# Constant products in TensorE's waits at stage borders, with a sigmoid, a wait and a product of rows moved

**Profile.** The page is one execution under the profiler, slowest core; times in us unless marked ns, Lnnn a source line. Parts: engine busy times, 40 slices in busy tenths (PEclk is TensorE's granted clock), DMA queues, the critical chain, the costliest instruction groups (busy, mean ns, idle before and its releaser), DMA issues. The chain is left out here.

```text
span 1803.0 us, 37075 instructions
## 1 busy us (share of the span) xinstructions
PE 1681.8 (93%) x16013; PEld 1132.2 (63%) x16013; DVE 606.9 (34%) x1568; ACT 415.8 (23%) x933; POOL 178.5 (10%) x220
## 2 busy tenths in 40 slices
PE   6999999998999999899999989969999999999892
PEld 3444446997777777644444445547787788787682
DVE  3533331002666666566655322262010011110003
ACT  4000000003666656410100012112121222122122
POOL 1205000000111110000000000001111111111110
PEclk9999999999999999999999999979999999999996
DMA  9873223301001007324443182149999999999985
GB/s 335 258 225 109 88 75 120 98 36 41 29 16 43 31 4 240 122 82 125 134 126 90 25 312 96 59 159 392 346 396 399 396 394 401 400 391 391 390 312 206
DMA packets 155456, 355.74 MB, mean 197 GB/s; under 512 B 15519, under 2 KB 94999, under 8 KB 138875
## 3 DMA queue, kind: packets, MB, share of 16 engines
q1 hardware_dynamic: 128112, 303.14, 45.1%
q0 software_dynamic: 13456, 27.93, 5.8%
q10 hardware_dynamic: 13724, 22.27, 3.5%
HBM read 321.58 MB, written 47.13 MB: 204 GB/s over the span
## 5 line engine op out<-in xcount | busy, mean ns | idle before, releaser
L2412 PE MATMUL psum<-sb_m_xT,sb_m_ring 128*64 128x64 f32 (+1 forms) x4096 | 177.6, 244 | 2.3 <-issue 1.6
L2412 PEld LDWEIGHTS psum<-sb_m_xT,sb_m_ring 128*64 128x64 f32 x4096 | 169.1, 137 | 16.2 <-issue 13.0
L2331 DVE TENSOR_TENSOR sb_m_hT<-psum,sb_m_sg 128x128 f32<-128x128 f32 (+1 forms) x64 | 22.0, 345 | 339.2 <-ACT sb_m_sg L2193 339.2
L2412 PE MATMUL psum<-sb_m_xT,sb_front 128*64 128x64 f32 (+1 forms) x2560 | 110.5, 242 | 9.7 <-issue 4.9
L2193 ACT ACTIVATE sb_m_sg<-psum 128x128 f32<-128x128 f32 (+1 forms) x64 | 20.5, 320 | 423.7 <-PE psum L2412 423.7
L2412 PEld LDWEIGHTS psum<-sb_m_xT,sb_front 128*64 128x64 f32 x2560 | 103.7, 138 | 19.4 <-issue 17.5
L1702 PE MATMUL psum<-sb_w_o_sb,sb_mT 128*128 128x512 f32 x256 | 114.4, 601 | 0.0
L717 PE MATMUL psum<-sb_vD,sb_room 128*128 128x512 f32 x240 | 104.6, 592 | 0.0
L973 ACT ACTIVATE sb_d_probs<-sb_d_probs,sb_d_nmax 128x640 f32<-128x640 f32 (+7 forms) x128 | 93.3, 736 | 5.2 <-DVE sb_d_nmax L1013 4.6
L2180 ACT ACTIVATE sb_m_xT<-psum,sb_rowmod 128x64 f32<-128x64 f32 (+1 forms) x256 | 84.6, 436 | 40.7 <-PE psum L2400 40.7
L749 PE MATMUL psum<-sb_b_wvd,sb_rows 128*128 128x256 f32 x384 | 88.9, 393 | 0.0
(11 more groups left out here) (339 smaller groups left out, 2350.8 us busy)
## 6 DMA issues: line engine op xcount, KB each, us to landing
sb_m_ring<-in_exp_w_dram SPq DMA_DIRECT2D x48, 2048.0 KB
sb_front<-in_exp_w_dram SPq DMA_DIRECT2D x30, 2048.0 KB, 21.2
sb_rows<-in_exp_w_dram SPq DMA_DIRECT2D x18, 2048.0 KB, 24.9
sb_g_ada<-in_ada_w_dram SPq DMA_DIRECT2D x16, 1024.0 KB, 5.2
d_qk<-sb_n_b_sel ACTq DMA_DIRECT2D x20, 512.0 KB, 3.1
sb_front<-in_w_in_dram SPq DMA_DIRECT2D x16, 512.0 KB, 5.2
sb_front<-d_qk SPq DMA_DIRECT2D x15, 512.0 KB, 7.1
sb_n_b_sel<-in_w_in_dram SPq DMA_DIRECT2D x10, 512.0 KB, 8.2
```

What stands on the lines that cost most here:

```text
L2412: mm = pe.matmul(k.psum[part, c // 2, col:col + w], views[which][:, kk, c * P + CAPS * h:c * P + CAPS * (h + 1)], x[:, kk, 0:w], start=(kk ...
```

**Old kernel.**

| | us or share |
|---|---|
| median of 3 executions | 1806.18 us |
| profiled execution, its own time | 1804.76 us |
| its span | 1803.0 us |
| TensorE matmuls busy | 1681.8 us (93%) |
| TensorE weight loads busy | 1132.2 us (63%) |
| VectorE busy | 606.9 us (34%) |
| ScalarE busy | 415.8 us (23%) |
| GpSimd busy | 178.5 us (10%) |
| mean granted TensorE clock | 0.974 |
| HBM traffic | 204 GB/s over the span |

**Computes.**

```python
mod = (silu(c) @ ada_w + ada_b)                  # shifts, scales and gates: sh1 sc1 g1 sh2 sc2 g2
h = rmsnorm(x, norm1) * (1 + sc1) + sh1
q_n, kv_n, gate_n, qkv_d, merge = split(h @ w_in)
gate_n = sigmoid(gate_n)
kc, vc = compress_blocks(...)                    # gelu MLP over 32-token blocks
o_nsa = gate_n[0] * o_compressed + gate_n[1] * o_selected + gate_n[2] * o_window
o_dil = dilated_attention(...)                   # 3 groups, combined by softmax denominators
merged = sigmoid(merge)[0] * (o_nsa @ w_up_nsa) + sigmoid(merge)[1] * (o_dil @ w_up_dil)
x = x + g1 * (merged @ w_o)
h = rmsnorm(x, norm2) * (1 + sc2) + sh2
# router: top-1 of 4 groups, top-2 of its 8 experts; each token passes two experts
y[token] += weight * ((silu(h @ w1[e]) * (h @ w3[e])) @ w2[e])
return rmsnorm(x + g2 * y, norm_f)
```

**Change tried.**

`idle_products` multiplies the identity by the first 512 columns of the constants, n times, into a PSUM bank that holds nothing wanted. Calls stand at nine places: the ends of the first five stages, after the first scores of nsa, at three places in the router, and behind the per-expert product at the head of the experts. Besides, the sigmoid of the gates runs after the eighth value job and no longer at the end of the projections; the last set's store of dilated rows has a semaphore of its own, which the merge stage waits for; and VectorE's product of the first block's hidden rows stands before the second table's index work.

```diff
@@ -209,6 +209,12 @@
                         last += 1
                     pool.sem_clear(range(first, last + 1))
                     first = min([n for n in numbers if n > last], default=last + 1)
+
+
+def idle_products(pe, k, bank, n):
+
+    for _ in range(n):
+        pe.matmul(k.psum[:, bank, :], k.ident, k.const[:, 0:BANK], start=True, stop=True)
 
 
 def settle(eng, passed):
@@ -461,6 +467,9 @@
             mod_row(3)
             mod_cols(2)
             mod_cols(3)
+            pe.wait_ge(s_evd, evacs[-1][0])
+            pe.wait_ge(s_eva, evacs[-1][1])
+            idle_products(pe, k, 4, 7)
 
 
 RUNS = (
@@ -536,6 +545,7 @@
         s_kT = k.s_kT
         s_zero, s_blk, s_hid, s_gelu, s_o, s_out, s_table = (k.sem("b_cmp_" + n) for n in (
             "zero", "blocks", "hidden", "gelu", "out_ps", "out", "tables"))
+        s_gates = k.sem("b_gates")
         w_in = k.w_in[0].rearrange("(k p) n -> p k n", p=P)
         pairs = [(col + 2 * P * i, col + 2 * P * i + gap, row + 2 * P * i, scale)
                  for col, gap, row, n, scale in RUNS for i in range(n)]
@@ -635,9 +645,10 @@
                             act.wait_ge(s_hid, 2 * kv + hc + 1)
                             act.activation(act1[:, kv, hc, :], k.psum[:, 2 * kv + hc, 0:NSA_KV * NC], ACT.Gelu_apprx_tanh
                                            ).then_inc(s_gelu, 1)
-            act.wait_ge(s_va, len(vjobs) // 2)
-            act.wait_ge(s_vd, len(vjobs) // 2)
-            act.activation(gates[:, :, :], graw[:, :, :], ACT.Sigmoid).then_inc(s_va, 1)
+                if n == OUT_AT + 2:
+                    act.wait_ge(s_va, NT // 2)
+                    act.wait_ge(s_vd, NT // 2)
+                    act.activation(gates[:, :, :], graw[:, :, :], ACT.Sigmoid).then_inc(s_gates, 1)
 
         @block.vector
         def _(dve):
@@ -771,6 +782,7 @@
                             mm = pe.matmul(k.psum[0:NC, 2, h * DH:(h + 1) * DH], act1[:, 1, hc, h * NC:(h + 1) * NC],
                                            w2c[:, 1, hc, :], start=(hc == 0), stop=(hc == 1))
                     mm.then_inc(s_o, 1)
+            idle_products(pe, k, 3, 2)
 
 
 class Ahead:
@@ -921,6 +933,8 @@
                                                q[half, i, t * P:(t + 1) * P], rhs, start=True, stop=True)
                                 if col + BANK >= width(t, kind):
                                     mm.then_inc(s_scores, 1)
+                if s == 0:
+                    idle_products(pe, k, OUT, 5)
                 v = s - 1
                 if 0 <= v < NS:
                     kinds = steps[v][2]
@@ -949,6 +963,8 @@
                                                turned[c % TURNED][:, pos * P + DH * h:pos * P + DH * (h + 1)], rhs,
                                                start=(j == 0), stop=(j == ntiles(t, kind) - 1))
                     mm.then_inc(s_summed, 1)
+            pe.wait_ge(s_biased, before[NS])
+            idle_products(pe, k, 0, 4)
 
         @block.scalar
         def _(act):
@@ -1048,13 +1064,14 @@
         k.stage = mem
         sb = lambda n, s, d=F32: k.sbuf(mem, "e_" + n, s, d)
         SETS = DIL_G * DIL_H // 2
+        last_stage = sb("last_stage", [P, NT, 2, DH + 2])
         q2 = sb("q2", [P, S])
         q = [q2 if n == 2 else spare[:, n, :] for n in range(SETS)]
         HELD = 4
         held = [(spare[:, 2, :], first_bias(k))] + [(sb(f"keys{n}", [P, S]), sb(f"bias{n}", [P, 2, 2 * P]))
                                                     for n in range(1, HELD)]
         keys, bias = ([held[n % HELD][j] for n in range(SETS)] for j in range(2))
-        stage = [sb(f"stage{n}", [P, NT, 2, DH + 2]) for n in range(SETS)]
+        stage = [sb(f"stage{n}", [P, NT, 2, DH + 2]) for n in range(SETS - 1)] + [last_stage]
         probs = [[sb(f"probs{i}{x}", [P, BANK]) for x in range(2)] for i in range(3)]
         s_in = [k.sem(f"e_in{n}") for n in range(SETS)]
         (s_passed, s_scores, s_biased, s_probs, s_turned, s_cact, s_cdve, s_summed, s_staged, s_store) = (
@@ -1115,19 +1132,20 @@
                     load(n + HELD)
                 sp.wait_ge(s_staged, NT // 2 * (n + 1))
                 st = stage[n][:, :, :, :].rearrange("p t x c -> p t (x c)")
+                stored = k.s_dil if n == SETS - 1 else s_store
                 rows = k.d_dil[g, :, 2 * i:2 * i + 2, :]
                 for half in range(2):
                     four = slice(4 * half, 4 * half + 4)
                     if g == 0:
                         sp.dma_start(rows.rearrange("(t p) h c -> p t (h c)", p=P)[:, four, :], st[:, four, :]
-                                     ).then_inc(s_store, 16)
+                                     ).then_inc(stored, 16)
                     elif g == 1:
                         sp.dma_start(rows.rearrange("(b j r) h c -> b j r (h c)", b=2, r=4)[half], st[:, half::2, :]
-                                     ).then_inc(s_store, 16)
+                                     ).then_inc(stored, 16)
                     else:
                         sp.dma_start(rows.rearrange("(m w) h c -> m w (h c)", w=8)[:, four, :], st[:, four, :]
-                                     ).then_inc(s_store, 16)
-            sp.wait_ge(s_store, 16 * 2 * SETS)
+                                     ).then_inc(stored, 16)
+            sp.wait_ge(s_store, 16 * 2 * (SETS - 1))
 
         @block.tensor
         def _(pe):
@@ -1172,6 +1190,8 @@
                                                vD[:, g, slot + m + 1 - ntiles(v, m) + j, 2 * i + x, :],
                                                start=(j == 0), stop=(j == ntiles(v, m) - 1))
                     mm.then_inc(s_summed, 1)
+            pe.wait_ge(s_biased, 4 * NS)
+            idle_products(pe, k, 0, 2)
 
         @block.scalar
         def _(act):
@@ -1304,6 +1324,7 @@
 
         @block.sync
         def _(sp):
+            sp.wait_ge(k.s_dil, 32)
             for g in range(DIL_G):
                 sp.dma_start(dl[:, g].rearrange("p t h c -> p t (h c)"),
                              k.d_dil[g].rearrange("(t p) h c -> p t (h c)", p=P)).then_inc(s_dl, 16)
@@ -1590,6 +1611,8 @@
                     product(c, M4, wm[:, 1, HK:], tok[3])
                     pe.wait_ge(s_sums, 4 * c + 4)
                     product(c, M3, sums[:, 3], quarter(1, 1))
+            pe.wait_ge(s_mod, U)
+            idle_products(pe, k, 6, 5)
 
 
 NBIG, CAPB, CAPS = 13, P, P // 2
@@ -1768,16 +1791,20 @@
                 mm = later(t, False)
             mm.then_inc(s_rank, 1)
             route(NT - 1)
+            pe.wait_ge(s_mul, 2 * NT - 2)
+            idle_products(pe, k, 1, 7)
             pe.wait_ge(s_hot, 2)
             pe.matmul(k.psum[:, 7, FIRST * NE:NT * NE], tri, both[:, FIRST:NT, :].rearrange("p t e -> p (t e)"),
                       start=False, stop=False)
             for t in range(FIRST, NT):
                 mm = later(t, t == NT - 1)
             mm.then_inc(s_rank, 1)
+            idle_products(pe, k, 1, 2)
             pe.wait_ge(s_hotr, 1)
             pe.matmul(k.psum[0:1, 0, 0:NE], k.const[0:NE, K_TOK:K_TOK + 1], hotr[0:NE], start=True, stop=True
                       ).then_inc(s_be_ps, 1)
             pe.wait_ge(s_be_ps, 1)
+            idle_products(pe, k, 1, 2)
 
         @block.vector
         def _(dve):
@@ -2305,6 +2332,16 @@
                 v.inc(dve.tensor_copy(w_big[halves[half], 0:NBIG], pairs(k.psum[:, 4, UNITS:UNITS + 2 * NBIG], half)))
             v.wait(dve)
             dve.tensor_copy(w_small[:, :], k.psum[:, 4, UNITS + 2 * NBIG:2 * UNITS]).then_inc(s_idx, 1)
+            def hidden(b):
+                for half in range(2):
+                    dve.wait_ge(s_silu, 2 * b + half + 1)
+                    if half == 0 and b >= 1:
+                        dve.wait_ge(s_y, b)
+                    up = k.psum[:, half, 0:4 * width[b]].rearrange("p (c g n) -> p c g n", c=2, g=2)[:, :, 1, :]
+                    tt(hT[:, 2 * half:2 * half + 2, 0:width[b]], up, sg[half][:, :, 0:width[b]], ALU.mult
+                       ).then_inc(s_hid, 1)
+
+            hidden(0)
             dve.wait_ge(s_slots, 2)
             tokens(7, UNITS, 2 * NOVER)
             for half in range(2):
@@ -2323,13 +2360,8 @@
                 dve.tensor_copy(g2half[part, :], g2row[part, BANK * half:BANK * (half + 1)]).then_inc(s_g2, 1)
             dve.wait_ge(s_g2, 2)
             for b in range(NE):
-                for half in range(2):
-                    dve.wait_ge(s_silu, 2 * b + half + 1)
-                    if half == 0 and b >= 1:
-                        dve.wait_ge(s_y, b)
-                    up = k.psum[:, half, 0:4 * width[b]].rearrange("p (c g n) -> p c g n", c=2, g=2)[:, :, 1, :]
-                    tt(hT[:, 2 * half:2 * half + 2, 0:width[b]], up, sg[half][:, :, 0:width[b]], ALU.mult
-                       ).then_inc(s_hid, 1)
+                if b >= 1:
+                    hidden(b)
                 dve.wait_ge(s_y, b + 1)
                 if b >= 2:
```

(3 more changed lines are left out.)

**Effect.** About level: a run takes 0.2% less time than it did.

The changed kernel takes 1803.41 us (median of 20 executions, 1797.93 to 1807.36) against 1806.7 us for the kernel before (20 executions, 1803.27 to 1809.62). The ratio is 0.998, with a 95% interval of 0.9972 to 0.9988: faster by 3.3 us, where 18 us were forecast. The profiled execution has a span of 1801.2 us and a mean granted clock of 0.986, for 1803.0 us and 0.974 before.

The account below looks back on a forecast made before the run. TensorE, busy 93%, was taken to bound nearly the whole span. Clock 13.7 plus moved waits 2.8, 1.6 and 3.6 made 21.7 us; less 3 and 1, about 18 us: 1788 us, range 1780 to 1798 us.

Parts of the forecast that it names:

- Products that run past their wait: At the stage borders and the gather: fillers of 592 ns each slightly overrun their waits, 1 us taken from the gain.
- The three moves: Waits that go: 2.8 us before merge, about 1.6 us at the projections' end, 3.6 us for the first block's gated rows.
- The clock: Behind stage borders: fillers keep the upper clock across most, saving 13.7 us, less 3 us for VectorE waits in nsa.
- the 27.5 us of half clock: Windows at half clock behind five borders and the first block's wait, 27.5 us in sum, half of it, 13.7 us, lost.
- Gains inside the experts carry on to the end: In the expert stage: TensorE paces the slots, so gains there reach the kernel's end; no size of its own.
- slack of the DMA: In the experts at 1260 us: DMA share of 0.53, taken as room for gains to carry on.
- The way to slower that was named: Fillers meet the low clock: sixteen take 19 us in an 8.3 us wait; about 1823 us; chance of slower 0.04.

**Why the prediction was wrong.**

It forecast 18 us and the kernel gained 3.3 us. The main cause is the length of the products of constants. Each is two matmul instructions and takes 0.87 us, and the prediction gave it 592 ns. With the counts cut to about half, so that they fit their waits (but for 1.4 us ahead of the first block), and nothing else altered, the kernel took 1790.5 us (0.9925 of before) and measured a second time 1787.2 us (0.9887 of before), against 1803.4 us (0.998 of before). The overlong products cost 10 to 17 us (the differences of the ratios, 0.0055 and 0.0093, of 1806 us); in the traces the spans differ by 14.3 and 16.1 us (1786.9 and 1785.1 us for 1801.2 us). With products that fit, the whole gain was 13.5 and 20.4 us by the ratios, on both sides of the 18 us. That nearness is partly luck, as the moves gave more than the prediction's terms and the clock less.

The terms of the sum, one by one:

- **Products that run past their wait: put at 1 us, measured at 10 to 17 us, the step that failed.** The prediction took the mean of a group's line, 592 ns, for the time of a product. That mean is the duration of one instruction in a pipeline, with its overlap, and the group's count of 240 is of instructions. Busy time by count (104.6 us by 240) is 0.436 us, and a product in the program makes two of them: all groups of that line hold 560 instructions for 280 products, and the 52 products of constants are 104 instructions. So, with the waits that the trace shows, seven products were 6.25 us in a wait of 3.6 us, and not 4.1 us; sixteen, the first of them at the low clock, were 15.7 us in a wait of 8.3 us, and not 9.5 us. With eight for those sixteen, and nothing else altered, the second expert block began 5.3 us earlier and the kernel took 1799.5 us. The next stage's first matmul came 3.4 us later behind the norm stage and 2.9 us later behind nsa. In the router the rank product came 2.3 us behind VectorE's rows. The Trainium skill's page FP8 and Floating Point Precision, section TensorE Precision Notes, counts four passes through the array for true FP32. If a pass takes one cycle for each of the 512 columns, four at 2.4 GHz are 853 ns, an estimate from that page. The trace agrees, with 0.87 us for a product.
- **The three moves (the sigmoid earlier, the store of dilated rows waited for later, the first block's gated rows earlier): put at 8.0 us, right in kind and too small.** With the moves alone the kernel took 1795.25 us, 10.1 us less than before, and measured a second time 1793.6 us, 15.0 us less. The wait for the stored rows gave its 2.8 us (TensorE waited 2.3 us before merge for 5.1 us). Placing the first block's gated rows earlier gave 5.5 us and not 3.6 us, since the stretch at half clock behind that wait (1244 to 1248 us before) went as well: from first gate/up product to second block it was 29.7 us and became 24.2 us. Moving the sigmoid cut the border's wait from 3.1 to 1.4 us, and that alone kept the clock up for the first scores behind it (1.99 us for 3.58 us). But the clock fell a few us later, at 432 to 440 us, and nsa as a whole took 246.1 us for 246.2 us in that trace and 244.7 us in the second.
- **The clock: put at 13.7 us, less 3 us.** The mechanism was right at the stage borders: the granted clock behind all six stayed at 1.00, and the mean rose from 0.974 to 0.986. It fell 4 us behind the last of them, at the head of the experts. The Trainium skill's page TensorE: Matmul & The Clock Gate, section What's actually happening, says that the throttled state is the default and that activity releases it; the trace agrees at the merge border, 0.50 at 756 us before and 1.00 after. The size was off. Products that fit, added to the moves, gave 4.8 and 6.4 us by the medians (3.4 and 5.4 us by the ratios), where 10.7 us were put down. Some 3 us of the difference came with the moves already, which took away the half clock in the first block and at nsa's first scores. About 1 us was never there: the 27.5 us of half clock that the prediction halved hold about 2 us in which TensorE still waited (at the first border it counted from 48 us, and the first matmul came at 48.87 us). In the traces of the two kernels timed side by side, TensorE was 6.6 us ahead at the second expert block, and 4.2 us of it came from the router and the head of the experts, where the prediction counted nothing. The borders ahead of them gave less than foreseen: nsa gave nothing in that pair (244.7 us without products and 244.8 us with them), since the clock fell 65 us into the stage instead (0.78 and 0.80 from 488 to 496 us), and in merge it fell twice in mid-stage, for 1.7 us each, where the kernel without products had one such fall.
- **Gains inside the experts carry on to the end: right in the main, but not for the reason given.** With eight products for sixteen ahead of the first block, the second block began 5.3 us earlier and the span was 4.5 us shorter. The reason was slack of the DMA, read from one window of 2 us with a share of 0.53. From 1300 to 1760 us the share was 0.99 in the kernel before, with TensorE busy for 446 of the 460 us. With the fewer products 18.2 us gained at the second block were 14.3 us at the end in one trace and 16.7 us were 16.1 us in the other.
- **The way to slower that was named, products that run at the low clock and so past their waits: half right.** They met it at 1206 to 1210 us, and in the kernel with the products alone at the first border (0.50 and 0.59 from 44 to 52 us). But they cost more than they filled at the upper clock already: seven took 6.25 us at 1.00 in the wait of 3.6 us. The products without the moves took 1816.9 us, 1.0069 of before, and were a loss.

By the ratios the gain of 3.6 us (0.002 of 1806 us) is 10.1 us from the moves and 3.4 us from products that fit, less 9.9 us for what the longer ones add; with the second measurement it is 15.0 and 5.4 us less 16.8 us. The last term is the rest of each sum, so that they close proves nothing. The independent witness is in the stage times: in the whole change the first matmul of the stages came later than with the fewer products by 3.7 us behind the norm stage and by 18.2 us at the second expert block, 5.3 us of them at the head of the experts. About 1.7 us of the 18.2 us are a mid-stage fall of the clock in merge that only the one trace had.

What stays open is how many falls of the clock in mid-stage an execution has. The merge stage had none, one or two of them in traces of kernels that do the same work there, and with the fewer products it took 297.8 us in one trace and 301.2 us in the other; no run here varied what sets them off. How much of the gain belongs to a single border is open as well, since the counts were cut at all places at once and only the sixteen by themselves.

**What to carry to other kernels.**

Filler work on an engine is only free while it ends before the other engines do. Take its length from the busy time of a like group divided by its count, multiply by the number of instructions that one call in the program makes, and choose too few rather than too many: three products for seven kept the clock up behind the norm stage as well. First shorten the wait itself: a wait cut from 3.1 to 1.4 us kept the clock up for the work right behind it (2.0 us) with no filler at all. Look for the clock further on too: what a border gained in nsa and in merge was taken back by a fall later in the stage. After such a change read the time of each stage's first instruction and not the list of waits, since filler turns waits into busy time and hides the loss.

**What the runs showed of the hardware.**

A product of 128x128 by 128x512 in float32 is two matmul instructions at a pace of 0.436 us each at the upper clock. In the kernel before, behind idle times of TensorE of 3.0 to 3.8 us at four stage borders, the granted clock was 0.50 to 0.62 in the next windows; behind the 1.4 us before nsa in the kernel with the moves alone it was 1.00 for the first scores. The clock also fell where TensorE waited for less: inside nsa behind waits of 1.7 us for VectorE, in five kernels with products and in one without; in the merge stage behind waits of 0.8 us and runs of matmuls of one column, to 0.57 to 0.74 in the lowest window of 4 us, with TensorE busy for 3.2 to 4.0 us of it; and ahead of the first block, behind 18 matmul instructions of one column and a wait of 1.2 us, to 0.64 and 0.51, while the sixteen products kept TensorE busy throughout. A busy engine is thus not sure of its clock here. In the expert stage the median time from issue to landing of a weight matrix was 21 and 25 us for two of the buffers before and 28 to 30 us after, while the traffic was the same (386 and 384 GB/s from 1300 to 1760 us) and the stage took as long from its second block on (551.5 and 552.0 us). Why it grew is not shown.
